# Expert gather with the selection stationary, biases folded into the first scatter, and a new order of the handover to the gated projection

## The diff under test

- The gather of a turn becomes four products of 512 columns, two token tiles by two column halves, with the selection (64 columns) stationary and `h` moving, into one bank. ScalarE copies it to `taken`, TensorE transposes it (four transposes, between the products with units 4 and 5), and VectorE scales all of it into `xsel` in one operation.
- `b_gu` is loaded once, not four times. `b_down` is loaded into `y`, and the gates of all experts are written to `gsel`, transposed ahead of the loop; the first turn's scatter then adds the bias. The product of gates and `b_down` behind the loop is gone.
- The weights of the gate products are loaded into ring slots 4 and 5, each when its last unit has been read, not after the loop.
- The projections, transposes, last scatters and gate products are put in another order; the projection (1, 1) now comes behind the gate products of the first token tile.

```diff
 def moe_biases_sync(k, sp, dram):
-    bgu, b_down = k.s(M_BGU, ROUNDS * E, 16), k.s(M_BDOWN, D)
-    for r in range(ROUNDS):
-        sp.dma_start(bgu[:, r * E:(r + 1) * E, :], dram["b_gu"]).then_inc(k.sem("b_loaded"), 16)
-    sp.dma_start(b_down[0:E, :], dram["b_down"].rearrange("o e d -> (o e) d")).then_inc(k.sem("b_loaded"), 16)
+    sp.dma_start(k.s(M_BGU, E, 16), dram["b_gu"]).then_inc(k.sem("b_loaded"), 16)
+
+def moe_down_biases_sync(k, sp, dram):
+    y, b_down = k.s(M_Y, 512), dram["b_down"].rearrange("o e d -> (o e) d")
+    for v in range(2):
+        sp.dma_start(y[v * SL:v * SL + E, :], b_down[:, columns_half(v)]).then_inc(k.sem("b_loaded"), 16)
...
-        sp.wait_ge(full_of["y",], last * GROUP + GROUP)
+        sp.wait_ge(k.sem("first_unit_read"), last * (GROUP * EXPERT_UNITS // 2) + (GROUP - 1) * EXPERT_UNITS // 2 + 2)
         with k.inside("ple"):
-            ple_weights_sync(k, sp, dram)
+            ple_weights_sync(k, sp, dram, 0)
+        sp.wait_ge(full_of["rows", 1], last * GROUP + GROUP)
+        with k.inside("ple"):
+            ple_weights_sync(k, sp, dram, 1)
             ple_small_sync(k, sp, dram)
...
+        def gather(*rows_of):
+            b = k.bank[TURN_KEYS["gather",]]
             for t in rows_of:
-                for j in range(4):
-                    c = 4 * half + j
-                    last = nc.tensor.matmul(b[:, j * P:(j + 1) * P], k.h[:, t, c * P:(c + 1) * P], sel[:, t, :],
-                                            start=(t + j == 0), stop=(t == 1 and j == 3))
+                for v in range(2):
+                    last = nc.tensor.matmul(b[v * SL:(v + 1) * SL, :], sel[:, t, 0:SL], k.h[:, t, v * 512:(v + 1) * 512],
+                                            start=(t == 0), stop=(t == 1))
+            return last
+
+        def taken_turned():
+            b = k.bank[TURN_KEYS["taken",]]
+            for j in range(4):
+                last = nc.tensor.transpose(b[:, j * P:(j + 1) * P], taken[:, j * P:(j + 1) * P], k.c("ident"))
+            return last
+
+        def selection_turned(b):
+            for t in range(NT):
+                last = nc.tensor.transpose(b[:, t * P:(t + 1) * P], gsel[:, t, :], k.c("ident"))
             return last
...
+        pe.wait_ge(*k.at("gate_ready", 1))
+        selection_turned(k.bank[TURN_KEYS["selT",]]).then_inc(full_of["selT",], 1)
+        pe.wait_ge(free_of["gather",], 1)
+        taken_turned().then_inc(full_of["taken",], 1)
         turns, groups_n = turns_of(pe)
...
                 pe.wait_ge(*k.at("sel_ready", it + 2))
-                b, full = turn_claim(pe, ("gather", 0), it)
-                gather_turn(b, 0).then_inc(full, 1)
+                _b, full = turn_claim(pe, ("gather",), it)
+                gather(0, 1).then_inc(full, 1)
                 transposed(1, it)
-                b, full = turn_claim(pe, ("gather", 1), it)
-                gather_turn(b, 1).then_inc(full, 1)
...
                 product(4, group, turn, b, acts[:, 0:4, :], True, False).then_inc(k.sem("first_unit_read"), 1)
+                _b, taken_full = turn_claim(pe, ("taken",), it)
+                pe.wait_ge(free_of["gather",], it + 2)
+                taken_turned().then_inc(taken_full, 1)
                 pe.wait_ge(*k.at("act_ready", it * 2 + 2))
                 product(5, group, turn, b, acts[:, 4:8, :], False, True).then_inc(full, 1)
...
-        b, full = k.claim(pe, ("gateT",))
-        pe.wait_ge(*k.at("gate_ready", 1))
-        for t in range(NT):
-            last = nc.tensor.transpose(b[0:E, t * P:(t + 1) * P], gate[:, t, 0:E], k.c("ident"))
-        last.then_inc(full, 1)
-        k.evacuated(pe, ("gateT",))
-        pe.wait_ge(*k.at("b_loaded", 16 * (ROUNDS + 1)))
-        for t in range(NT):
-            for v in range(2):
-                nc.tensor.matmul(k.bank[4 + 2 * t + v][:, :], gateT[0:E, t, :], b_down[0:E, v * 512:(v + 1) * 512], start=False, stop=False)
-        for key in (("selT",), ("y",)):
-            turn_evacuated(pe, key, turns)
-        scatter(last=True)
-        with k.inside("ple"):
-            ple_first_pe(k, pe)
+        with k.inside("ple"):
+            pe.wait_ge(*k.at("proj_arrived", 16))
+            pe.wait_ge(*k.at("p_loaded", 16))
+            ple_proj_pe(k, pe, 0, 0)
+        turn_evacuated(pe, ("y",), turns)
+        for t in range(NT):
+            scatter((t,), last=True)
+        with k.inside("ple"):
+            ple_proj_pe(k, pe, 0, 1)
+            ple_turned_pe(k, pe, 0)
+            ple_proj_pe(k, pe, 1, 0)
...
+        act.wait_ge(full_of["gather",], 1)
+        nc.scalar.copy(taken, k.bank[TURN_KEYS["gather",]][:, :]).then_inc(free_of["gather",], 1)
+        act.wait_ge(full_of["selT",], 1)
+        nc.scalar.copy(gselT, part(k.bank[TURN_KEYS["selT",]], NT, P)).then_inc(free_of["selT",], 1)
...
+                    if half == 1:
+                        b, free = turn_filled(act, ("gather",), it)
+                        nc.scalar.copy(taken, b[:, :]).then_inc(free, 1)
...
+        for t in range(NT):
+            ins = V_.tensor_scalar(gsel[:, t, :].rearrange("p (v n) -> p v n", v=2)[:, :, 0:E], bc(ex[:, t, :].unsqueeze(1), [P, 2, E]),
+                                   den[:, t:t + 1], None, ALU.mult)
+        ins.then_inc(k.sem("gate_ready"), 1)
...
-        def take(half, b, free):
-            V_.tensor_tensor(xsel[:, 4 * half:4 * half + 4, :], part(b, 4, P)[:, :, 0:SL],
-                             bc(gain[:, 4 * half:4 * half + 4].unsqueeze(2), [P, 4, SL]), ALU.mult).then_inc(free, 1)
+        def take(b, free):
+            V_.tensor_tensor(xsel.rearrange("p (v j) n -> p j v n", v=2), b[:, :].rearrange("p (j v n) -> p j v n", j=4, v=2),
+                             bc(gain.rearrange("p (v j) -> p j v", v=2).unsqueeze(3), [P, 4, 2, SL]), ALU.mult).then_inc(free, 1)
...
+def ple_gate_weights(k, v):
+    return k.ring[4 + v][:, :]
...
+def ple_proj_pe(k, pe, t, v):
+    words = PLE_WORDS[2]
     w = k.ring[0][:, 0:words].rearrange("p (c n) -> p c n", c=2)
     pT = k.ring[0][:, words:words + 2 * S].rearrange("p (c n) -> p c n", c=2)
+    b, full = k.claim(pe, ("proj", v, t))
+    for c in range(2):
+        last = k.nc.tensor.matmul(b[:, :], pT[:, c, t * P:(t + 1) * P], w[:, c, v * 512:(v + 1) * 512], start=(c == 0), stop=(c == 1))
+    last.then_inc(full, 1)
+
+def ple_turned_pe(k, pe, t):
+    for v in range(2):
+        b, full = k.claim(pe, ("norm", 0, t, v))
+        for j in range(4):
+            c = 4 * v + j
+            last = k.nc.tensor.transpose(b[:, j * P:(j + 1) * P], k.x[:, t, c * P:(c + 1) * P], k.c("ident"))
+        last.then_inc(full, 1)
+
+def ple_gate_pe(k, pe, t, v):
+    hT, w = k.s(PLE_HT, KC, S), ple_gate_weights(k, v).rearrange("p (c n) -> p c n", n=512)
+    if t == 0:
+        pe.wait_ge(*k.at(f"ple_arrived{v}", 16))
+    for c in range(KC):
+        if c % 4 == 0:
+            k.evacuated(pe, ("norm", 0, t, c // 4))
+            if c == 0:
+                b, full = k.claim(pe, ("pgate", v, t))
+        last = k.nc.tensor.matmul(b[:, :], hT[:, c, t * P:(t + 1) * P], w[:, c, :], start=(c == 0), stop=(c == KC - 1))
+    last.then_inc(full, 1)
...
         k.enter("ple")
-        ple_gate_pe(k, pe)
+        ple_gate_pe(k, pe, 0, 0)
+        ple_turned_pe(k, pe, 1)
+        ple_gate_pe(k, pe, 0, 1)
+        ple_proj_pe(k, pe, 1, 1)
+        ple_gate_pe(k, pe, 1, 0)
+        ple_gate_pe(k, pe, 1, 1)
```

More of the change, by code:

```diff
@@ L1803, in _ @@
             load(half)
+        sp.wait_ge(*k.at("zeros_ready", 1))
+        with k.inside("moe"):
+            moe_down_biases_sync(k, sp, dram)
         sp.wait_ge(*k.at("rev_ready", 1))
@@ L1972, in _ @@
         link = chain_of(dve, k.dve_step, k.linked)
+        nc.vector.memset(k.s(M_Y, 512), 0.0)
         link(nc.vector.memset(k.hT[:, 0:2, :], 0.0))
@@ L2054, in router_pe @@
     last.then_inc(full, 1)
-TURN_KEYS = {("rows", 0): 0, ("gu", 0): 2, ("rows", 1): 1, ("gather", 0): 0, ("gu", 1): 3, ("gather", 1): 1, ("selT",): 2, ("y",): 3}
-TURN_BEFORE = {("rows", 0): ("gather", 0), ("rows", 1): ("gather", 1), ("gu", 0): ("selT",), ("gu", 1): ("y",),
-               ("gather", 0): ("rows", 0), ("gather", 1): ("rows", 1), ("selT",): ("gu", 0), ("y",): ("gu", 1)}
+TURN_KEYS = {("rows", 0): 0, ("gu", 0): 2, ("rows", 1): 1, ("gather",): 0, ("gu", 1): 3, ("taken",): 1, ("selT",): 2, ("y",): 3}
+TURN_BEFORE = {("rows", 0): ("gather",), ("rows", 1): ("taken",), ("gu", 0): ("selT",), ("gu", 1): ("y",),
+               ("gather",): ("rows", 0), ("taken",): ("rows", 1), ("selT",): ("gu", 0), ("y",): ("gu", 1)}
 def moe_uses(start):
@@ L2090, in turn_filled @@
     def turn_filled(eng, key, it):
-        eng.wait_ge(full_of[key], it + (2 if key[0] == "gather" else 1))
+        eng.wait_ge(full_of[key], it + (2 if key[0] in ("gather", "taken", "selT") else 1))
         return k.bank[TURN_KEYS[key]], free_of[key]
@@ L2098, in experts_part @@
```

(116 more changed lines are left out.)

27 lines of the change are left out of this document (12 added, 15 removed).

## The program it belongs to

```
h      = rms_norm(x, g_ffn)
gates  = softmax over the 4 best of (h @ w_router + b_router)
for each expert e:                       # tokens that chose e, 64 at a time
    gu   = h[tokens of e] @ w_gate_up[e] + b_gate_up[e]
    gate = min(gate half, 7); up = clip(up half, -7, 7)
    y    = ((up + 1) * gate * sigmoid(1.702 * gate)) @ w_down[e] + b_down[e]
    x[tokens of e] += gates[:, e] * y
x = x + sigmoid(rms_norm(x, g_ple) @ w_ple_gate) * (p @ w_ple_proj)
x = rms_norm(x, g_final)                 # and on to the two layers
```

## The kernel as it stood

| | before |
|---|---|
| time, median of 3 (lowest to highest) | 2469.76 us (2467.59 to 2471.13) |
| span of the profiled execution | 2465.0 us |
| PE busy | 2426.4 us (98%) |
| DVE, ACT, POOL busy | 924.0, 887.1, 1010.1 us |
| mean DMA rate over the span | 265 GB/s |
| expert loop, from its first to its last product | 119.95 to 1033.68 us |

### Its profile

One profiled execution on the slowest core, in us unless ns is written; L12 is line 12 of the kernel. 1 busy time (PEld: TensorE's weight loads), 2 busy tenths in 40 slices (PEclk: granted clock), 3 DMA queues, 4 the chain that ended last, 5 costly groups with the idle time before them and its releaser, 6 DMA issues.

```text
span 2465.0 us, 34958 instructions
## 1 busy us (share of the span) xinstructions
PE 2426.4 (98%) x13879; PEld 1715.0 (70%) x13879; DVE 924.0 (37%) x1746; ACT 887.1 (36%) x1455; POOL 1010.1 (41%) x428
## 2 busy tenths in 40 slices
PE   8999999999999999999999999999999999999999
PEld 6744444444444444468889899888888898998887
DVE  5622222222222222253238764332432378653322
ACT  6411111111111111154457634544444477425443
POOL 0000000000000000038878445788788795546986
PEclk9999999999999999999999999999999999999999
DMA  7799999999999999935555333465555553324554
GB/s 285 292 399 428 430 430 429 430 429 430 430 429 430 429 430 430 381 120 199 189 168 178 105 103 129 155 209 189 177 189 193 169 175 120 120 95 154 200 185 144
DMA packets 96703, 653.66 MB, mean 265 GB/s; under 512 B 10880, under 2 KB 13232, under 8 KB 69968
## 3 DMA queue, kind: packets, MB, share of 16 engines
q1 hardware_dynamic: 96592, 652.11, 68.1%
HBM read 651.01 MB, written 1.06 MB: 265 GB/s over the span
## 4 chain that ended last, share of the span: by engine, by line
PE 87%; DMA 9%; DVE 1%; ACT 1%; issue 1%; POOL 0%; SPq 0%; DVEq 0%; ACTq 0%
PE bank L2221 20%; PE bank L831 13%; PE bank L631 10%; PE bank L633 10%; PE bank L632 10%; PE bank L832 7%; DMA ring<-in_expert_units 5%; DMA scratch<-in_expert_units 4%; PE bank L2208 4%; PE bank L1226 3%; PE bank L2229 2%; PE bank L2551 1%; PE bank L2237 1%; PE bank L1104 1%; PE bank L1075 1%
## 5 line engine op out<-in xcount | busy, mean ns | idle before, releaser
L618 POOL TENSOR_TENSOR w_lo<-raw,w_hi 128x1024 fp32r<-128x1024 f32 (+2 forms) x424 | 1009.9, 2410 | 1442.5 <-ACT w_hi L612 1442.5
L2221 PE MATMUL bank<-ring,scratch 128*64 128x512 f32 x2304 | 514.1, 596 | 12.8 <-DMA ring<-in_expert_units 11.7
L831 PE MATMUL bank<-hT_both,w_hi 128*128 128x512 f32 x1408 | 496.2, 398 | 1.7 <-DVE hT_both L722 1.7
L612 ACT CAST w_hi<-raw 128x1024 fp32r<-128x1024 f32 (+2 forms) x424 | 421.1, 1042 | 166.6 <-PE bank L633 159.2
L832 PE MATMUL bank<-hT_both,w_lo 128*128 128x256 f32 x1408 | 394.8, 280 | 0.0
L2221 PEld LDWEIGHTS bank<-ring,scratch 128*64 128x64 f32 x2304 | 160.5, 137 | 327.6 <-issue 321.7
L831 PEld LDWEIGHTS bank<-hT_both,w_hi 128*128 128x128 f32 x1408 | 264.7, 188 | 67.0 <-issue 3.0
L2461 DVE TENSOR_TENSOR scratch<-bank,scratch 128x512 f32<-128x512 f32 x64 | 44.3, 692 | 597.3 <-PE bank L2237 593.2
L832 PEld LDWEIGHTS bank<-hT_both,w_lo 128*128 128x128 f32 x1408 | 265.9, 189 | 0.6
L909 DVE TENSOR_REDUCE scratch<-bank 128x256 f32<-128x512 f32 x88 | 60.9, 692 | 356.6 <-PE bank L832 356.6
L2221 PE MATMUL bank<-scratch 128*64 128x512 f32 x768 | 172.1, 596 | 3.1 <-DMA scratch<-in_expert_units 3.1
(11 more groups left out here) (380 smaller groups left out, 3371.9 us busy)
## 6 DMA issues: line engine op xcount, KB each, us to landing
ring<-in_expert_units SPq DMA_DIRECT2D x144, 2048.0 KB, 29.6
raw<-in_layer_halves SPq DMA_DIRECT2D x408, 512.0 KB, 3.9
scratch<-in_expert_units SPq DMA_DIRECT2D x48, 2048.0 KB, 30.5
ring<-in_first_units SPq DMA_DIRECT2D x11, 1024.0 KB, 10.4
scratch<-in_ple_units SPq DMA_DIRECT2D x2, 2048.0 KB, 11.0
raw<-in_layer_halves SPq DMA_DIRECT2D x8, 424.0 KB, 3.2
scratch<-in_norm_gains SPq DMA_DIRECT2D x6, 512.0 KB, 5.8
raw<-in_layer_halves SPq DMA_DIRECT2D x4, 384.0 KB, 3.2
```

What stands on the lines that cost most here:

```text
L612: k.nc.scalar.copy(k.w[0][i % SPLIT_SLOTS][:, at], k.raw[n % RAW_SLOTS][:, 0:at.stop - at.start]).then_inc(k.shared("weights_hi"), 1)
L618: k.nc.gpsimd.tensor_tensor(k.w[1][i % SPLIT_SLOTS][:, at], k.raw[n % RAW_SLOTS][:, 0:at.stop - at.start], k.w[0][i % SPLIT_SLOTS][:, at], ...
L831: nc.tensor.matmul(bank[:, :], w[0], both, start=start, stop=False)
L2221: last = nc.tensor.matmul(b[g * SL:(g + 1) * SL, :], lhsT[:, c, :], w[:, c, g, :], start=start and c == 0, stop=stop and c == 3)
```

## On the chip

New time over old: 1.0045, so close to no change.

| | before | after |
|---|---|---|
| time, median of 4 each | 2468.68 us | 2479.3 us |
| ratio after to before (95% interval) | | 1.0045 (1.0033 to 1.0057) |
| span of the profiled execution | 2465.0 us | 2476.8 us |
| PE busy | 2426.4 us | 2394.5 us |

The change makes the kernel 10.6 us slower, though TensorE works 32 us less. The forecast was 2473.5 us, with 2465 to 2480 as its range. In the rows PE is TensorE, ACT ScalarE, DVE VectorE, POOL GpSimd and SPq the sync engine's queue; a granted clock of 1.00 is 2.4 GHz, one of 0.50 is 1.2 GHz.

The account below looks back on a forecast made before the run. The prediction took the weight stream (DMA, 430 GB/s) to bound the loop. Loads starting -1.0 -6.05 -1.6 +13.7 = about 5 us later, with 1.10 us of slack, put the layers 3.5 to 4 us later: 2473.5 us, range 2465 to 2480.

Parts of the forecast that it names:

- In the loop DMA sets the pace: Expert loop: the weight stream is the limit, 29.3 us a turn, so TensorE's saving of about 1 us a turn becomes waiting.
- the last turn: Last turn of the expert loop: the only one to keep the faster gather's saving, -1.0 us.
- The loop's start costs nothing: Start of the expert loop: copy, transposes and a wider take cost about what faster first gathers give back, 0.
- the bias products and the slow scatter go: Behind the loop: bias products and their wait go, -5.45 and -0.6 us; the scatter falls to its loop time, -1.6.
- two gate products come ahead of the loads: Behind the loop: the last projection waits for half of 27.48 us of gate products, delaying the layer's weight loads, +13.7 us.
- slack: Ahead of the layer: the ScalarE and VectorE chain from casts to last sigmoid had only 1.10 us on TensorE.
- The clock: Ahead of the layer and after the loop: idle TensorE's clock falls, time 2478 us; no chance of its own stated.
- The forecast's 3.7 us: Start of the layers: predicted 3.5 to 4 us later, from loads about 5 us later and the chain's slack.

## Afterwards

### Why the prediction was right in its direction and too small

**The main cause.** The change moves the last small projection behind two of the four gate products. The sync engine starts the first layer's weight loads when that projection is done, so they start at 1061.6 us instead of 1052.0. ScalarE works in program order and has the casts of these weights ahead of its first sigmoid, so it stands idle for 10.5 us with finished products to read; its last sigmoid comes 8.4 us later, and the layer 8.8. Three runs show it. With the projection put back ahead of the gate products, the changed kernel takes 2468.9 us instead of 2479.3, level with before (ratio 1.0003). With only that projection moved in the kernel before, it takes 15.1 us more. And with the loads left late but the casts put behind two sigmoids, it takes 2465.5 us, against 2466.5 for before on that chip.

The Trainium skill (Perfetto Trace Analysis, "Per-engine timelines") says that the execution queues of ScalarE, VectorE and GpSimd are strictly first in, first out; ScalarE's rows agree, with the 10.5 us of idle time ahead of the cast that vanish when the cast is moved.

Point by point:

- *In the loop DMA sets the pace, and a gather that is about 1 us faster becomes waiting, except in the last turn, which keeps 1.0 us*: right, but for the last turn, the first term that was mis-sized. PE idles 1.5 us a turn, before 0.5, and the loop takes 909.8 us from its first load on, before 909.6. But 0.87 us of a turn's waiting are for VectorE's activations, which the longer gather used to cover, so the last turn became only 0.3 us shorter.
- *The loop's start costs nothing, since the longer way by the copy and the transposes is paid for by the faster gathers*: wrong in its sum, the second term that was mis-sized. The two do cancel: with the old gather put back, the first product comes only 0.1 us earlier. But the start costs 2.8 us in the trace by two other ways. VectorE computes the gates of the first scatter before it counts the turns, and the first product comes 1.0 us later; this is read from the traces, no run moved the count alone. And the granted clock falls to 0.50 at 118 us, so that the first two units take 8.87 us instead of 7.09. With the old gather put back, or with products of zeros in PE's gaps, the clock stays at 1.00 there and they take 7.09 us again. In the medians of these two runs only 0.6 and 0.1 us of that are seen, so the size in the time stays open.
- *Behind the loop, the bias products and the slow scatter go, but two gate products come ahead of the loads*: right in sign and size. Forecast +13.7 - 6.05 - 1.6 = +6.1 us from the loop's end to the loads, measured +6.4.
- *Some 1.1 to 1.5 us of slack absorb part of it*: right, 1.3 us.
- *The clock*: the third term that was mis-sized, and it was set at 0. It stood in the forecast only as the way to a slower time, 2478 us, which is near where the kernel came out. PE idles 7.8 and 4.3 us ahead of the layer, and the clock is at 0.50 up to 1101 us. With products that nobody reads put into these two gaps, and nothing else changed, the kernel takes 2476.4 us, 2.9 less.

So the reason was the forecast one, and its size was too small. The forecast's 3.7 us, with 0.7 for the last turn, 2.8 for the loop's start and 2.9 for the clock ahead of the layer, make 10.1 of the 10.6. Only the 2.9 were seen in a time; the rest of the sum is of the traces. The forecast was 5.8 us too low, and the time lies inside the range only at its upper end, which allowed for a fallen clock. The Trainium skill (TensorE: Matmul & The Clock Gate, "What's actually happening") says that a gate lets PE's clock through at one of two rates by how busy PE has been of late; the clock's rows agree, with 1.00 and 0.50 (2.4 and 1.2 GHz) and a fall within each of the two idle stretches ahead of the layer.

What stays open: the terms of the traces add up to the 11.8 us between the two profiled executions, of which 1.5 come late in the layers for a reason that was not found. The runs with one part undone can't simply be added, since putting the projection back also undoes most of the clock's loss (10.4 and 2.9 us overlap) and lets another wait come up. A check by another way, an estimate: 15.1 us for the projection moved alone, less 7.7 for the bias products and the scatter, plus 2.8 for the loop's start, is 10.2. Whether the loop's start costs 0 or 3 us of the time could be told only by a narrower measurement.

### What to carry to other kernels

When products are put in another order, look for what else waits on each of them: a load that is started by "this product is done" moves with it, and an engine that works in program order and handles the loaded data passes the delay on to all that is queued behind. A delayed load does little harm when the engine that needs it has its other work first; here moving one block of casts was worth as much as undoing the reordering (0.9994 and 1.0003 of the time before). The same holds in small for VectorE at the loop's start, which has a new computation ahead of the count that the loop's start waits for. A shorter product saves nothing beyond the point where the next one waits for another engine: of 1.0 us that the gather saved a turn, 0.87 were that. And count an idle stretch that a change opens on TensorE twice, as the time that it lasts and as the half-clock work behind it.

### What the runs showed of the hardware

- In after the clock fell at the loop's start (1.00 up to 116 us, 0.50 from 119) with no long idle stretch ahead of it: 0.71 us was the longest from 110 us until it fell. PE was busy for 2.29 of the 3 us from 113 to 116, before for 2.86, where it kept 1.00. Ahead of the layer it fell in idle stretches of 7.8 and 4.3 us.
- Products of nothing but zero columns, six of them in the gaps ahead of the loop, went with a clock of 1.00 from 110 to 130 us.
- The scatter's 3.51 us behind the old loop went with a clock of 0.50 (1037 to 1043 us), which fell while the bias products on 32 rows ran (0.70 from 1036 to 1037). With those products gone the clock is 1.00 there and the scatter takes 1.92 us.
- Sixteen float32 products of 128 columns, the old gather, take 3.77 us in the chain; four of 512 columns with 64 stationary columns, which gather the same rows, take 1.72 us.
